# Turning the values one step ahead of the first level, and loads and exponentials of the first attention item

### What does this kernel compute?

```python
xn = rmsnorm(x, norm_g)
h = xn @ w_in                                  # 2048 -> 5648
qa, ka, va, ga, qg, kg, vg, gg, lr = jnp.split(h, SPLITS, axis=-1)
...
# attention, per chunk of 64 queries over 192 keys
s = jnp.einsum('bnqgrd,bnkgd->bngrqk', qb, kband) * ATT_SCALE
p = sink_softmax(s, sink)
o = jnp.einsum('bngrqk,bnkgd->bnqgrd', p, vband)
...
# linear attention, per chunk
decay = jnp.exp(jnp.where(causal, diff, -jnp.inf))
att = jnp.einsum('bijhd,bjhd->bhij', qc[:, :, None] * decay, kc)
o = (jnp.einsum('bhij,bjhe->bihe', att, vc)
     + jnp.einsum('bihd,bhde->bihe', qc * jnp.exp(bcum), S))
S = (jnp.exp(blast)[..., None] * S
     + jnp.einsum('bjhd,bjhe->bhde', kc * jnp.exp(blast[:, None] - bcum), vc))
...
mix = jnp.concatenate([o_attn * jax.nn.silu(ga), o_gla * jax.nn.silu(gg)], axis=-1)
return x + mix @ w_out
```

### What was edited?

In the linear tiles `values` comes one step ahead of `level(0)` where it came one step behind it; in the first linear tile `level(2)` moves from step 40 to 41 as well. In the first attention item the loads of the next tile's queries and keys move from ACT's queue to SP's, behind a wait for the last scores; ACT copies the first outputs out, does the fourth group of exponentials, then the copies of the third group of probabilities, and only then starts the store of the outputs. Four stages of that item and the sum of squares move by one step.

```diff
@@ -469,12 +469,20 @@
                 load_qk(sp, 0)
                 load_values(sp, 0)
 
+            def second_attention_loads():
+                for n in range(1, NG):
+                    sp.wait_ge(s_store[n], 16 * J_ATT)
+                sp.wait_ge(sa_s, 8)
+                load_qk(sp, 1)
+
             def store_item(j, row, n_rows, gates=None):
 
 
                 for n in range(NG):
                     if n == 1 and type(j) is int and j == N_QK - 1:
                         first_attention_loads()
+                    if n == 1 and type(j) is int and j == J_ATT:
+                        second_attention_loads()
                     sp.wait_ge(s_staged, j * NG + (n + 4))
                     sp.dma_start(h_t[ds(row, n_rows), PAD + n * TN:PAD + n * TN + TN],
                                  stage[n][0:n_rows, :]).then_inc(s_store[n], 16)
@@ -532,7 +540,10 @@
 
             for i, (j0, j1, col, gates, next_gates) in enumerate(RUNS):
 
-                with sp.Fori(j0, j1 - 1) as j:
+                if i == 0:
+                    load_w(j0 + 1, col + P, P)
+                    store_item(j0, col, P, gates)
+                with sp.Fori(j0 + (i == 0), j1 - 1) as j:
                     load_w(j + 1, (j - j0) * P + (col + P), P)
                     store_item(j, (j - j0) * P + col, P, gates)
                 if i + 1 < len(RUNS):
@@ -646,10 +657,10 @@
                       17: at((scores, 2)), 19: at((turn, 1, 0)), 21: at((turn, 1, 1)), 25: at((outputs, 0), (scores, 3)),
                       28: at((turn, 2, 0)), 30: at((turn, 2, 1)), 40: at((turn, 3, 0)), 42: at((turn, 3, 1))}
             if first:
-                return {5: at((scores, 0)), 15: at((scores, 1)), 20: at((scores, 2)), 24: at((turn, 0, 0)),
+                return {6: at((scores, 0)), 15: at((scores, 1)), 20: at((scores, 2)), 24: at((turn, 0, 0)),
                         26: at((turn, 0, 1)), 28: at((turn, 1, 0)), 30: at((turn, 1, 1)),
-                        31: at((scores, 3)), 34: at((outputs, 0)), 36: at((turn, 2, 0)), 38: at((turn, 2, 1)),
-                        44: at((turn, 3, 0)), 46: at((turn, 3, 1)), 47: at((outputs, 1), (scores, 0, t + 1))}
+                        31: at((scores, 3)), 34: at((outputs, 0)), 36: at((turn, 2, 0)), 39: at((turn, 2, 1)),
+                        43: at((turn, 3, 0)), 45: at((turn, 3, 1)), 47: at((outputs, 1), (scores, 0, t + 1))}
             stages[46] = at((outputs, 1)) if last else at((outputs, 1), (scores, 0, t + 1))
             return stages
 
@@ -660,9 +671,6 @@
                 self.act = act
 
             def load(self, t):
-                if type(t) is int and t == 1:
-                    for n in range(1, NG):
-                        self.act.wait_ge(s_store[n], 16 * J_ATT)
                 load_qk(self.act, t)
 
             def first(self):
@@ -691,6 +699,10 @@
                     act.activation(a_pt[g % 2][:, j, :], bank_t[:, 0:3 * P], ACT.Copy).then_inc(sa_pt, 1)
 
             def copy_out(self, t, pair):
+                self.take_out(t, pair)
+                self.store_out(t, pair)
+
+            def take_out(self, t, pair):
                 act = self.act
                 act.wait_ge(sa_o, 2 * t + (pair + 1))
                 act.wait_ge(sa_st, 64 * t + 32 * pair + 16)
@@ -698,6 +710,9 @@
                 act.activation(out[:, :, 0, :], bank_o[0][:, 0:256].rearrange("p (j n) -> p j n", j=2), ACT.Copy)
                 act.activation(out[:, :, 1, :], bank_o[1][:, 0:256].rearrange("p (j n) -> p j n", j=2), ACT.Copy)\
                    .then_inc(sa_out, 1)
+
+            def store_out(self, t, pair):
+                act = self.act
                 act.wait_ge(sa_out, 2 * t + (pair + 2))
                 for half in range(2):
                     row = (2 * pair + half) * 256
@@ -714,14 +729,15 @@
 
                 def part_1():
                     self.exps(t, 2)
+                    if type(t) is int and t == 0:
+                        self.take_out(t, 0)
+                        self.exps(t, 3)
+                        self.copy_probs(t, 2)
+                        self.store_out(t, 0)
+                        return
                     self.copy_out(t, 0)
-                    if type(t) is int and t == 0:
-                        self.copy_probs(t, 2, (0,))
-                        self.exps(t, 3)
-                        self.copy_probs(t, 2, (1,))
-                    else:
-                        self.copy_probs(t, 2)
-                        self.exps(t, 3)
+                    self.copy_probs(t, 2)
+                    self.exps(t, 3)
                     if not (type(t) is int and t == NTP - 1):
                         self.load(t + 1)
 
@@ -968,11 +984,11 @@
 
             logits, values, diagonal, keys, level, outputs, _ = linear_stages(pe, t)
             if first:
-                steps = (3, 17, 21, 29, 47)
-                quarters = (28, 34, 40)
+                steps = (3, 17, 21, 28, 47)
+                quarters = (29, 34, 41)
             else:
-                steps = (4, 16, 20, 28, 47)
-                quarters = (27, 33, 39)
+                steps = (4, 16, 20, 27, 47)
+                quarters = (28, 33, 39)
             stages = dict(zip(steps, (logits, diagonal, keys, values, outputs)))
             if not first:
                 stages[11] = linear_stages(pe, t - 1)[-1]
@@ -1934,7 +1950,7 @@
             item(N_Q + 1, norm=True, norm_before=True)
             pe.wait_ge(s_tab, 16 * 27)
 
-            item(J_ATT, norm_before=True, stages=attend_pe(pe, 0, first=True), sum_at=4)
+            item(J_ATT, norm_before=True, stages=attend_pe(pe, 0, first=True), sum_at=5)
             with pe.Fori(J_ATT + 1, J_DEC - 1) as j:
                 item(j, stages=attend_pe(pe, j - J_ATT))
             item(J_DEC - 1, stages=attend_pe(pe, NTP - 1, last=True))
```

### Where does the old version spend its time?

The page is one execution under the profiler, slowest core; times in us unless marked ns, Lnnn a source line. Parts: engine busy times, 40 slices in busy tenths (PEclk is TensorE's granted clock), DMA queues, the critical chain, the costliest instruction groups (busy, mean ns, idle before and its releaser), DMA issues.

```text
span 1764.1 us, 31556 instructions
## 1 busy us (share of the span) xinstructions
PE 1741.0 (99%) x11517; PEld 1608.4 (91%) x11517; DVE 788.9 (45%) x1646; ACT 506.1 (29%) x1157; POOL 517.9 (29%) x482
## 2 busy tenths in 40 slices
PE   6999999999999999999999999999999999999999
PEld 6999999989999999999999999999999888888887
DVE  6545555554545521111566666552322453454333
ACT  5411111143334310000344444430012343343332
POOL 3224324422232242423555555543242000000000
PEclk9999999999999999999999999999999999999999
DMA  7322221443444332212333433344535665765654
GB/s 241 119 98 75 74 70 49 119 117 93 116 105 125 96 92 76 80 55 75 100 105 91 133 92 101 102 141 151 155 94 166 216 219 163 230 205 168 199 164 137
DMA packets 246128, 220.82 MB, mean 125 GB/s; under 512 B 26018, under 2 KB 210676, under 8 KB 244596
## 3 DMA queue, kind: packets, MB, share of 16 engines
q1 hardware_dynamic: 171828, 176.68, 32.0%
q10 hardware_dynamic: 74232, 43.23, 9.0%
HBM read 169.71 MB, written 52.24 MB: 126 GB/s over the span
## 4 chain that ended last, share of the span: by engine, by line
PE 92%; DVE 3%; DMA 2%; ACT 1%; issue 1%; POOL 1%; ACTq 1%; SPq 0%; DVEq 0%
PE p L1876 19%; PE p L1878 18%; PE p L1877 18%; PE p L1970 7%; PE p L1974 7%; PE p L1972 7%; PE p L604 1%; DVE far_q L1169 1%; PE p L1912 1%; PE p L1914 1%; PE p L1913 1%; PE p L632 1%; PE p L931 1%; PE p L616 1%; PE p L950 1%
## 5 line engine op out<-in xcount | busy, mean ns | idle before, releaser
L1876 PE MATMUL p<-x_hi,w_lo 128*128 128x384 f32 x2016 | 696.3, 345 | 0.0
L1878 PE MATMUL p<-x_hi,w_hi 128*128 128x384 f32 x2016 | 675.6, 335 | 0.0
L1877 PE MATMUL p<-x_lo,w_hi 128*128 128x384 f32 x2016 | 674.2, 334 | 0.0
L1876 PEld LDWEIGHTS p<-x_hi,w_lo 128*128 128x128 f32 x2016 | 378.6, 188 | 18.7 <-issue 13.5
L560 POOL TENSOR_TENSOR w_hi<-raw,small 128x512 fp32r<-128x512 f32 x168 | 178.1, 1060 | 693.4 <-PE p L1878 670.0
L1877 PEld LDWEIGHTS p<-x_lo,w_hi 128*128 128x128 f32 x2016 | 379.0, 188 | 0.2
L1878 PEld LDWEIGHTS p<-x_hi,w_hi 128*128 128x128 f32 x2016 | 378.3, 188 | 0.0
L564 POOL TENSOR_TENSOR w_lo<-raw,w_hi 128x512 fp32r<-128x512 f32 x168 | 221.1, 1316 | 13.2
L2193 DVE TENSOR_TENSOR w_lo<-raw,w_hi 128x512 fp32r<-128x512 f32 x192 | 132.2, 691 | 206.0 <-ACT w_hi L1824 205.9
L1824 ACT ACTIVATE w_hi<-raw 128x512 fp32r<-128x512 f32 x192 | 120.7, 631 | 241.5 <-PE p L1974 214.0
L1970 PE MATMUL p<-w_hi,x_lo 128*128 128x512 f32 x570 | 160.2, 389 | 0.3 <-DVE w_lo L2193 0.3
(11 more groups left out here) (195 smaller groups left out, 1707.5 us busy)
## 6 DMA issues: line engine op xcount, KB each, us to landing
raw<-in_w_out SPq DMA_DIRECT2D x192, 256.0 KB, 3.3
raw<-in_w_in SPq DMA_DIRECT2D x168, 256.0 KB, 4.2
h_t<-xn SPq DMA_DIRECT2D x126, 192.0 KB, 1.9
work<-h_t SPq DMA_DIRECT2D x24, 384.0 KB, 6.1
out<-work SPq DMA_DIRECT2D x36, 256.0 KB, 4.5
work<-h_t ACTq DMA_DIRECT2D x16, 512.0 KB, 4.6
work<-h_t ACTq DMA_DIRECT2D x32, 256.0 KB, 3.3
work<-in_x_prompt SPq DMA_DIRECT2D x32, 256.0 KB, 5.1
```

The lines of the kernel that those rows point to most:

```text
L1876: pe.matmul(out, w_lo[:, k, :], x_hi[:, k, tok], start=(k == 0), stop=False)
L1877: pe.matmul(out, w_hi[:, k, :], x_lo[:, k, tok], start=False, stop=False)
L1878: mm = pe.matmul(out, w_hi[:, k, :], x_hi[:, k, tok], start=False, stop=(k == KT - 1))
```

### How fast was the old version?

| what | value |
|---|---|
| time, median of 3 runs | 1765.01 us (1764.82 to 1766.47) |
| the profiled execution: its own time | 1765.92 us |
| the profiled execution: its span | 1764.1 us |
| PE busy | 1741.0 us (99%) |
| DVE busy | 788.9 us (45%) |
| POOL busy | 517.9 us (29%) |
| ACT busy | 506.1 us (29%) |
| mean granted TensorE clock | 1.0 of full speed |

### Faster or slower?

The kernel needs nearly the same time, 0.4% more.

| | before | after |
|---|---|---|
| time, median | 1765.05 us (1764.77 to 1766.47, 6 runs) | 1772.63 us (1771.53 to 1773.79, 6 runs) |
| the profiled execution: its own time | 1765.92 us | 1773.46 us |
| the profiled execution: its span | 1764.1 us | 1771.6 us |
| PE busy | 1741.0 us | 1740.4 us |
| DVE busy | 788.9 us | 800.9 us |

The ratio is 1.004, 95% interval 1.003 to 1.005. TensorE has the same work in both; DVE alone is busy 12.0 us longer with the same 1646 instructions.

A forecast was written before the change was run, and what follows sets the result against it. The prediction took TensorE to bound the kernel. Gains of 2.4 us (linear tiles) and 1.5 us (first attention item), less about 0.1 us for new small waits, took 3.8 us off 1765.0: 1761.2 us, range 1759.9 to 1763.5.

The forecast's parts named there:

- a gain of 2.4 us in the linear tiles: Eight linear tiles: TensorE's waits for far_q ahead of level 0, 2.4 us in all, would all go.
- one of 1.5 us in the first attention item: First attention item: the fourth group's division begins almost 2 us sooner, removing TensorE's 1.6 us wait; counted as 1.5 us.
- TensorE bounds the kernel: Whole kernel: TensorE is busy 1741.0 of 1764.1 us, so only its waits where the change acts can be won.
- the values cover the wait of the first level: Linear tile shown: transposes of 1.03 us, turned first, cover the 0.35 us wait; level 0 begins near 943.55, 1.2 us later.
- the step that put the later third level aside: Linear tiles: level 2's preparation moving 1.2 us plus 0.5 us, costing 6.4 us, 1768 us, was doubted; slower had chance 0.04.
- The doubt: Linear tiles, level 2's preparation: POOL and DVE would overlap less than now, so the 1768 us case was doubted.
- new small waits: Deduction in the sum, no place given: about 0.1 us off the gains of 2.4 and 1.5 us.

The follow-up runs named there:

- products made later: The kernel before with one extra VectorE instruction of some 0.65 us ahead of the third level's products in each linear tile; 1769.66 us, ratio 1.002.

### Why the prediction failed

The prediction was 1761.2 us, from a gain of 2.4 us in the linear tiles and one of 1.5 us in the first attention item, less 0.1 us; a slower kernel was given a chance of 0.04. 1772.6 us was measured, against 1765.05 us before.

**The cause.** The products of the third level (`level(2)`; far_q, three VectorE instructions) and GpSimd's split of the next weights came to run at the same time. In the third tile the products began 1.01 us ahead of the split before the change and 0.22 us ahead of it after (949.37 and 949.59). Counted from TensorE's turning of the keys in that tile, they began 0.38 us later, as the values now come ahead of the first level (`level(0)`), which releases GpSimd's preparation for them, and the split began 0.41 us sooner, of which 0.25 us showed also where only the wait of the first level was gone and the values kept their place. Two of the three then had to wait for a GpSimd instruction, they took 3.01 us in place of 1.09, and TensorE waited 1.36 to 1.53 us for them in each of the eight linear tiles, 11.4 us in all where it had waited 2.2 us for the first level. With the whole change kept and the split alone held back until the products are done, they take 1.09 us, and the kernel takes 1761.0 us, 11.6 us less than the change. With the steps of the linear tiles alone changed it took 1775.4 us; with the first attention item alone, 1762.9 us.

**Right: TensorE bounds the kernel, and the values cover the wait of the first level.** TensorE's busy time is all but unchanged (1741.0 and 1740.4 us), and after the change the first level waits in none of the tiles. The prediction put the first level of the third tile near 943.55, 1.23 us later, and it began at 943.60. That the two are so close is luck: the tile as a whole lay 0.30 us later, and within it the first level moved by 0.98 us. The gain was put at 2.4 us in eight tiles; seven tiles waited, 2.2 us in all, and the eighth wait, 0.18 us with the decode tokens, stayed.

**Right in part: the first attention item.** 1.5 us was forecast, as the division of the fourth group's probabilities would begin almost 2 us sooner; the wait of 1.6 us for it went. It began 1.59 us sooner (378.70 for 380.29; the 379.07 of the prediction is the addition ahead of it, which began 1.50 us sooner, at 377.57), and it also took 1.86 us in place of 3.70, which the prediction did not count: it had run beside three of GpSimd's split instructions and now met fewer. The part by itself gave 2.8 us, since the waits of the first level in the linear tiles fell from 2.2 to 0.35 us along with it.

**Wrong: the step that put the later third level aside.** The prediction named the way: GpSimd prepares the third level once the first is through, this chain moves by 1.2 us and 0.5 us more where the engines contend, and the third level waits 0.8 us in each tile, 1768 us in all. (By these figures the products end at 949.78 + 1.7 = 951.48, 0.5 us behind a level due near 951, not 0.8.) It then doubted this, as VectorE and GpSimd would overlap less than before. Up to the end of GpSimd's preparation that held: the preparation began 1.32 us later (944.57 for 943.25) and ended only 0.67 us later (947.56 for 946.89), or 1.02 and 0.37 us within the tile. The doubt stopped one instruction too early. The slack of the products had been read against the level that needs them (949.78 to near 951). The nearer limit was the start of GpSimd's next work, with which they have to take turns: the split started at 949.70 in the kernel before, 0.08 us ahead of the products' end. The contention, put at 0.5 us and then left out of the sum but for 0.1 us of new small waits, was 1.92 us in the third tile (3.01 less 1.09) and as much in the first (3.87 us, less the 1.95 us of the kernel before).

**The sum, mended.** 11.4 - 2.2 us in the linear tiles, less 1.6 us in the attention item, is 7.6 us; the medians differ by 7.58 us. The agreement to hundredths is luck: TensorE's other waits grew by 0.7 us, and its busy time fell by 0.6 us. That the kernel with the split held back stands at 1761.0 us, near the predicted 1761.2, is luck as well: against the kernel before, the attention item gave 2.8 us in place of 1.5, and the linear tiles 1.9 us more (1762.88 less 1761.02) in place of 2.4.

The Trainium skill (SBUF — State Buffer, section "SBUF: two separate sides") says that VectorE and GpSimd share a pair of ports as an exclusive lock, held for a whole instruction, where the VectorE instruction has two SBUF inputs and GpSimd reads SBUF, while the other engine blocks. The trace agrees: in the third tile the two products that waited, with two SBUF inputs each, ended 0.29 and 0.15 us after the end of a split instruction.

### What carries over to other kernels?

The slack of an instruction is not only the time until its result is needed. Where it shares something with another engine, look at when that engine's next instruction starts, and at what starts it: here the products came 0.38 us later in their tile and took 1.92 us longer, because the other engine's work is started by TensorE and does not move along. It even came 0.41 us sooner: a wait taken off TensorE brings forward whatever TensorE starts. When a move makes VectorE's work collide with GpSimd's, hold back the one that has time: one wait ahead of the split gave 11.6 us back.

### What was not expected of the hardware?

The slow-down comes in steps, one for each product that has to wait for a GpSimd instruction. By the start of the products relative to the start of the split:

| kernel and tile | start of products less start of split | products take |
|---|---|---|
| before, third tile | 948.69 - 949.70 = -1.01 us | 1.09 us |
| before, first tile | 875.36 - 875.96 = -0.60 us | 1.95 us |
| products made later, second tile | 914.74 - 915.22 = -0.48 us | 1.93 us |
| products made later, fourth tile | 988.58 - 989.00 = -0.42 us | 3.01 us |
| the change, third tile | 949.37 - 949.59 = -0.22 us | 3.01 us |
| the change, first tile | 873.74 - 873.62 = 0.12 us | 3.87 us |

Between the third and the fourth line the start differs by 0.06 us and the products by 1.08 us. All 48 tiles of the six kernels fall on these steps: 1.09 to 1.10 us where the products begin 0.99 us or more ahead of the split, 1.93 to 1.95 us at 0.61 to 0.48 us ahead, 3.00 to 3.03 us at 0.42 to 0.04 us ahead, and 3.85 and 3.87 us at 0.12 us behind it. The first tile of the change, where the third level had been moved to step 41, is in this timeline:

```profile
873.62 1.10 POOL L571 TENSOR_TENSOR w_hi<-raw,small 128x512 fp32r<-128x512 f32 x1 [1.68 <-PE p L1894]
873.74 3.87 DVE L1185 TENSOR_TENSOR far_q<-work,far_q 128x384 f32<-128x384 f32 x3
...
877.67 0.55 PE L947 MATMUL p<-far_q,work 128*32 128x48 f32 x32 [1.53 <-DVE far_q L1185]
```

VectorE's predicated copies, whose data come from PSUM, did not mind: the six of the second level took 1.38 us beside the split in the kernel before (949.70), and 1.37 us after the change, where they began at 952.30 and GpSimd ran nothing until 953.86.

A few hundredths of a microsecond between the starts of two instructions decide for many tiles. Before, GpSimd's L1255 began at 938.46 and VectorE's L1166 at 938.50, and VectorE's took 1.20 us; with the attention item alone VectorE's began at 936.37 and GpSimd's at 936.38, VectorE's took 0.59 us, and the tile's first level no longer waited. In the one tile of that kernel whose first level still waited, the fourth, VectorE's began behind GpSimd's and took 1.21 us:

```profile
972.98 0.83 POOL L1271 TENSOR_TENSOR work<-work 128x384 f32<-128x384 f32 x1 [2.29 <-PE p L927]
973.01 1.21 DVE L1182 TENSOR_TENSOR work<-work 128x384 f32<-128x384 f32 x1
...
976.83 0.82 PE L947 MATMUL p<-far_q,work 128*32 128x96 f32 x24 [0.35 <-DVE far_q L1185]
```

In the sixteen tiles of these two kernels the first level waited in just the eight where VectorE's instruction took 1.00 us or more, and in none of the eight where it took 0.59 us. The recorded starts tell the two cases apart only narrowly: in four tiles of the kernel with the attention item alone VectorE's began 0.02 to 0.03 us behind GpSimd's and still took 0.59 us. So the slowed instruction goes with the wait tile by tile, and its going accounts for the fall from 2.2 to 0.35 us; no run here changes the order of the two alone.
